# Reordering the weight transfers around the output projection of a two-layer encoder kernel on one Trainium2 core

## Chip, cores and metric

One core of a Trainium2 chip runs the whole program in one launch. The metric is device time in microseconds; the median of a few executions is compared, and one execution was profiled. Engines: TensorE (PE, with its weight loads PEld), VectorE (DVE), ScalarE (ACT), GpSimd (POOL) and SyncE (SP). Transfers from device memory into on-chip memory are issued by SP, in the order of its program, and run on 16 transfer engines.

## The reference

Two layers (DEPTH = 2) over a sequence of 256 tokens of width 1024. Each layer has a mixer, whose merged output goes through w_o, and then a mixture of 16 experts of which each token uses 2, beside a shared expert. Both are scaled, shifted and gated by rows computed from one condition vector c through w_ada ("ada" below).

```python
for l in range(DEPTH):
    mod = silu(c) @ w_ada[l] + b_ada[l]
    sh1, sc1, gt1, sh2, sc2, gt2 = split(mod, 6)
    h = rmsnorm(x, g_mix[l]) * (1 + sc1) + sh1
    x = x + gt1 * mixer(h, ...)        # ends: (sigmoid(ga)*ya + sigmoid(gb)*yb) @ w_o
    h = rmsnorm(x, g_ffn[l]) * (1 + sc2) + sh2
    x = x + gt2 * moe(h, ...)
# moe: router scores choose 2 of 16 experts per token;
# routed = sum_e combine * (silu(h@w_e_gate) * (h@w_e_up)) @ w_e_down
# shared = (silu(h @ w_s_gate) * (h @ w_s_up)) @ w_s_down
```

All data are float32. The weights are read once, 212 MB in all.

## The kernel before

**The ring.** All large weights pass through a ring of five slots of 2 MB (16 KB on each of 128 partitions). The list `chunks` is written out by hand; each entry has its pieces (one DMA each) and the signal that frees its slot. SP goes through the list in order. For entry n it first waits for the signal of entry n - 5, then issues the pieces (line 640). Whatever stands behind a waiting entry in the list waits too. Around the change the list of the first layer is: the last gate half (gb1), two ada slices, w_attn_out, an ada slice of this layer, slice 0 of the next layer's first ada group, `wo0`, `wo1` (the column halves of w_o), slices 1 to 3 of the next layer's ada group, `shared` (w_s_gate and w_s_up in four pieces), and then the experts: `("gu", l, 1, 0)` and `("gu", l, 1, 1)` (gate and up weights of the second pass), the down weights of the first pass, and so on. The second layer has no next layer, so it has no such four ada slices there. The ring slot of `shared` in the first layer is the one that `wo0` had, which is free when the third group of w_o products is done.

**Outside the ring.** The gate and up weights of the first expert pass have no slot: two halves of 2 MB each, `early[0]` and `early[1]`, lie over parts of the work buffer that the mixer has done with. SP loads them on reaching the entries that `EARLY_BEFORE` and `EARLY_TOO_BEFORE` name, after waiting for the last head's q and k to be turned (early[0]) and for the merged mixer output (early[1]). The shared expert's down weights go to `sdown_sb` (1 MB), issued after the entry that the test at line 679 names; in the second layer behind a wait for the first layer's use of them.

**The order on PE.** After the attention heads come the products with w_attn_out, an ada reduction (line 1826), and five groups of w_o products (line 2141): tile 1 with `wo0` and `wo1`, tile 0 with `wo0`, then two half-width groups of tile 0 with `wo1`. Ahead of the last group PE turns (transposes) the normalized tile 1 and waits for the third group's result to be added to x. Then follow a block of the shared expert (line 2154), the ada reduction of the next layer (first layer only), a second shared block, the turning of tile 0, the router (line 2174), and more shared blocks among the router's steps; then the tokens are gathered by expert and the seven expert passes run (lines 2292 and 2321). From the third pass on the experts are taken in an order by load, which SP reads from memory; it can issue those weights only when the order is there.

**The order on VectorE.** `add_gated` adds a group's gated result to x (lines 1468 and 1469), `norm_tile` normalizes a tile (line 1168) with a reciprocal root that GpSimd computes as a power (line 719), `modulate_half` scales and shifts the turned tile (line 1200). In the first layer `scale_rows` (lines 1405 and 1407) stands between them and multiplies the four ada slices of the next layer, two instructions a slice, in an order written by hand:

```python
add_gated(0)
if more: scale_rows(s3, 2, 3)     # waits for ada slice 1
add_gated(1)
if more: scale_rows(s3, 4)        # waits for ada slice 2
...
norm_tile(l, 6, 1)
add_gated(2)
```

Of the kernel before, what the change touches and what calls it, by code (L numbers as in the profile page):

```python
# [58 lines left out]
def trunk(nc, x, c, positions, w_ada, b_ada, g_mix, g_ffn, w_in, conv_w, g_q_a, w_uq, g_kv_a, w_ukv,  # L59
          g_qn, g_kn, w_conv_out, w_attn_out, w_o, w_router, b_router, w_e_gate, w_e_up, w_e_down,  # L60
          w_s_gate, w_s_up, w_s_down, out):
    _, S, D = x.shape
    L = w_in.shape[0]
    CW = w_conv_out.shape[1]
# [56 lines left out]
    with ExitStack() as ctx:  # L121
# [326 lines left out]
        chunks, number = [], {}  # L448
# [40 lines left out]
        def gate_up_pieces(l, i, part_no):  # L489


            n = PASS_EXPERTS[i]
            m = C // n
            first = part_no * m
            step = min(m, 4)
            return [(2 * C, (2 * k + g) * m + q - first, 0,
                     expert_rows(w, l, i, k, q // 4, slice(q % 4, q % 4 + step)))
                    for k in range(n) for g, w in enumerate((w_e_gate, w_e_up)) for q in range(first, first + m, step)]
# [57 lines left out]
                if i:  # L556
                    down_chunks(l, i - 1)

        EARLY_BEFORE = lambda l: ("wo0", l)
        EARLY_TOO_BEFORE = lambda l: ("shared", l)  # L560

        def slot(key, k):

# [39 lines left out]
        def _(sp):  # L603
# [4 lines left out]
            def load_further_extras(l):  # L608

                listed = sp.value_load(n_extras[0:1, 0:1], min_val=0, max_val=EXTRAS)  # L610
                before = sp.value_load(passes_before[0:1, 0:1], min_val=0, max_val=L * ITERS)
                first = number["down", l, STEPS - 1, 1] - 2
                slots = [ring[:, (first + k) % RING, :] for k in range(3)]
                with sp.If(listed > 0):
                    with sp.Fori(0, ITERS) as j:
                        with sp.If(listed > 2 * j):

                            sp.wait_ge(*down_psum(l, 2 * STEPS))
                            for k in range(2):
                                e = listed_expert(2 * j + k)  # L620
                                dst = slots[k].rearrange("p (k n) -> p k n", k=2 * C)
                                for g, w in enumerate((w_e_gate, w_e_up)):
                                    for h in range(2):
                                        at = g * C + 4 * h
                                        sp.dma_start(dst[:, at:at + 4, :], feature_rows_of(w, l, e, h)) \
                                            .then_inc(x_loaded_w.sem, 16)
                                dst = slots[2].rearrange("p (k n) -> p k n", k=2 * FC)
                                sp.dma_start(dst[:, k * FC:(k + 1) * FC, :],
                                             w_e_down[l, bass.ds(e, 1)].rearrange("e (c p) n -> p (e c) n", p=P)) \
                                    .then_inc(x_loaded_w.sem, 16)  # L630

                            sp.wait_ge(x_free.sem, j + before + 1)
                            sp.sem_inc(x_slots_free.sem, 1)

            def load(slot_at, pieces, signalled):
                for rows, a, at, src, *own in pieces:
                    if callable(src):
                        src = src(experts)
                    dst = slot_at.rearrange("p (k n) -> p k n", k=rows)[:, a:a + src.shape[1], at:at + src.shape[2]]
                    sp.dma_start(dst, src).then_inc((own[0] if own else signalled).sem, 16)  # L640

            experts = {}
            for n, (pieces, _) in enumerate(chunks):
                for l in range(L):
                    for i in range(FIXED_PASSES, STEPS):
                        if n == number["gu", l, i, 0]:
                            if i == FIXED_PASSES:
                                sp.wait_ge(*order_ready(l))
                            experts[i] = [sp.value_load(place_i[0:1, e:e + 1], min_val=0, max_val=E - 1)
                                          for e in range(FIRST[i], FIRST[i + 1])]  # L650
                    if n == number["down", l, STEPS - 1, 1] + 2:
                        sp.wait_ge(*extras_ready(l))
                        load_further_extras(l)
                if n == 0:
                    for t in range(T):
                        sp.dma_start(x_sb[:, t, :], x[0, t * P:(t + 1) * P, :]).then_inc(x_loaded[t].sem, 16)
                for l in range(L):
                    if n == number[EARLY_BEFORE(l)]:

                        sp.wait_ge(*qkT_psum(l, NH))  # L660
                        load(early[0], gate_up_pieces(l, 0, 0), early_loaded[0])
                    if n == number[EARLY_TOO_BEFORE(l)]:

                        sp.wait_ge(*merged_ready(l, 4))
                        load(early[1], gate_up_pieces(l, 0, 1), early_loaded[1])
                if n >= RING:

                    sp.wait_ge(*chunks[n - RING][1])
                load(ring[:, n % RING, :], pieces, slot_loaded[n % RING])
                if n == 0:  # L670
                    sp.wait_ge(params_loaded.sem, 16 * 6)
                for l in range(L):
                    if n == (number["cc", l] if l else number["first", 3]):

                        if l:
                            sp.wait_ge(*moe_psum(l - 1))
                        sp.dma_start(uq_sb, w_uq[l].rearrange("(c p) n -> p c n", p=P)).then_inc(latw_loaded.sem, 16)
                        sp.dma_start(ukv_sb, w_ukv[l]).then_inc(latw_loaded.sem, 16)
                    if n == number["shared", l]:

                        if l:
                            sp.wait_ge(*s_down_psum(l - 1))
                        sp.dma_start(sdown_sb[:, :, :], w_s_down[l].rearrange("(c p) n -> p c n", p=P)) \
                            .then_inc(sdown_loaded.sem, 16)
# [66 lines left out]
        def _(act):  # L751
# [52 lines left out]
            def square_mixed(l):  # L804

                for n, (row, first, width, _) in enumerate(WO_GROUPS):
                    act.wait_ge(*mix_added(l, n + 1))
                    square(row, first, width, first // (BANK // 2) // 2 + (n == 4)).then_inc(mix_squares.sem, 1)
                    if n == 2:
                        act.wait_ge(*gain_ready(l, 2))  # L810
                        for q in range(C):
                            if q % 2 == 0:
                                act.wait_ge(*xnT_first(l, q // 2 + 1))
                            a = q % 2 * S + P
                            ins = nc.scalar.activation(hT[:, q, P:2 * P], psum[:, 3 + q // 2, a:a + P], ACT.Identity,
                                                       bias=sh_of(l, 1)[:, q:q + 1], scale=gain[:, l % 2, 1, q:q + 1])
                        ins.then_inc(hT_first.sem, 1)
# [1630 lines left out]
```

## Time and profile before

| | us |
|---|---|
| median of 3 runs | 712.97 |
| lowest and highest | 712.35, 713.04 |
| the profiled execution's own time | 712.4 |
| its span, first to last instruction | 710.7 |
| busy: PE, PEld, DVE, ACT, POOL | 679.2, 463.7, 387.2, 153.3, 36.6 |

PE is busy for 96% of the span, at a mean granted clock of 0.992 of full speed. The transfer engines moved 213.81 MB, a mean of 301 GB/s over the span. Times in the rows below are microseconds from the start of the span, the first column the start and the second how long.

### The profile page before, as it was taken

How to read it: one execution, taken by the hardware profiler on the slowest of the kernel's cores; microseconds unless marked ns; L12 is line 12 of the kernel's file. 1: busy time of each engine (PE TensorE's matmuls, PEld its weight loads, DVE VectorE, ACT ScalarE, POOL GpSimd, SP SyncE). 2: the span in 40 equal slices, each digit the busy share in tenths (PEclk: the TensorE clock that was granted, in tenths of full speed). 3: DMA queues.
4: the chain of work that ended last, by engine and by line, in shares of the span. 5: the costliest groups of instructions: out<-in, count | busy, mean ns of one | idle time of the engine just before them, and what ended most of it. 6: DMA issues, size and time to landing. Idle time of an engine off the chain costs nothing.

```text
span 710.7 us, 9075 instructions
## 1 busy us (share of the span) xinstructions
PE 679.2 (96%) x3341; PEld 463.7 (65%) x3341; DVE 387.2 (54%) x789; ACT 153.3 (22%) x368; POOL 36.6 (5%) x35
## 2 busy tenths in 40 slices
PE   6999999999898999999889999999999999999996
PEld 4788788887746844534357878888875685553442
DVE  3665085856868855256451033776664376424835
ACT  3002322223002313211131122123310212321111
POOL 1000030020021000000000001100200000000000
PEclk8899999999999999999999999999999999999999
DMA  9999544686999799999999333368896917999994
GB/s 319 364 378 378 217 160 138 244 341 255 401 403 408 281 321 349 389 373 389 390 393 391 116 136 119 119 236 330 347 344 234 411 51 245 346 383 379 394 389 173
DMA packets 81623, 213.81 MB, mean 301 GB/s; under 512 B 7390, under 2 KB 16676, under 8 KB 76456
## 3 DMA queue, kind: packets, MB, share of 16 engines
q1 hardware_dynamic: 78448, 211.57, 79.2%
q10 hardware_dynamic: 3128, 1.63, 0.9%
q8 instruction: 28, 0.46, 0.3%
q14 instruction: 19, 0.16, 0.1%
HBM read 212.13 MB, written 1.05 MB: 300 GB/s over the span
## 4 chain that ended last, share of the span: by engine, by line
PE 84%; DMA 7%; DVE 3%; ACT 2%; SPq 2%; issue 1%; ACTq 1%; POOL 0%; DVEq 0%; POOLq 0%
PE psum L1870 27%; PE psum L2292 12%; PE psum L2141 7%; PE psum L2321 6%; PE psum L1815 4%; PE psum L1948 4%; PE psum L2154 4%; PE psum L2205 4%; DMA ring<-in_w_e_down 3%; PE psum L2336 3%; DMA ring<-in_w_o 2%; PE psum L2246 2%; SPq L640 2%; PE psum L2100 2%; PE psum L1994 2%; PE psum L1933 2%
## 5 line engine op out<-in xcount | busy, mean ns | idle before, releaser
L1870 PE MATMUL psum<-hT,ring 128*128 128x256 f32 x768 | 169.9, 379 | 0.0
L1870 PEld LDWEIGHTS psum<-hT,ring 128*128 128x128 f32 x768 | 145.7, 190 | 20.5 <-issue 0.8
L2292 PE MATMUL psum<-ring,work 128*32 128x512 f32 (+2 forms) x448 | 85.4, 594 | 3.2 <-DVE work L1607 1.9
L2292 PEld LDWEIGHTS psum<-ring,work 128*32 128x32 f32 (+2 forms) x448 | 29.5, 129 | 56.9 <-issue 53.8
L1870 PE MATMUL psum<-work,ring 128*128 128x256 f32 x256 | 56.2, 380 | 1.9 <-DVE work L1391 1.1
L2141 PE MATMUL psum<-ring,work 128*128 128x512 f32 (+1 forms) x160 | 56.2, 508 | 1.5 <-DMA ring<-in_w_o 1.5
L1870 PEld LDWEIGHTS psum<-work,ring 128*128 128x128 f32 x256 | 48.4, 190 | 10.1 <-DVE work L1391 2.0
L2321 PE MATMUL psum<-ring,work 128*32 128x512 f32 (+2 forms) x256 | 51.3, 597 | 1.5 <-DMA ring<-in_w_e_down 1.5
L1407 DVE SCALAR_TENSOR_TENSOR work<-ring,c_act,work 128x2048 f32<-128x2048 f32 x21 | 49.6, 2361 | 2.2 <-DMA ring<-in_w_ada 1.9
L1815 PE MATMUL psum<-ident,work 128*128 128x128 f32 (+3 forms) x266 | 40.4, 282 | 9.9 <-POOL minus_half L713 2.9
L1815 PEld LDWEIGHTS psum<-ident,work 128*128 128x128 f32 (+3 forms) x266 | 30.4, 141 | 27.4 <-issue 17.4
L2141 PEld LDWEIGHTS psum<-ring,work 128*128 128x128 f32 x160 | 29.9, 190 | 26.7 <-issue 22.8
L1742 DVE SCALAR_TENSOR_TENSOR w_lat<-psum,slot_weight,gate_rows 128x512 f32<-128x512 f32 x28 | 20.9, 748 | 45.8 <-PE psum L2321 45.8
L719 POOL TENSOR_TENSOR rstd<-mean_sq,minus_half 128x1 f32<-128x1 f32 (+2 forms) x14 | 21.3, 1520 | 353.6 <-DVE mean_sq L1151 191.7
L1030 ACT ACTIVATE y_high<-w_lat 128x512 fp32r<-128x512 f32 x28 | 17.7, 631 | 99.5 <-DVE w_lat L1748 99.5
L2321 PEld LDWEIGHTS psum<-ring,work 128*32 128x32 f32 (+2 forms) x256 | 15.9, 129 | 29.2 <-issue 25.6
L1407 DVE SCALAR_TENSOR_TENSOR w_lat<-ring,c_act,w_lat 128x2048 f32<-128x2048 f32 x14 | 33.1, 2368 | 0.2
L1948 PE MATMUL psum<-hT,ring 128*128 128x256 f32 x128 | 32.2, 409 | 1.1 <-ACT hT L842 1.1
L2154 PE MATMUL psum<-hT,ring 128*128 128x128 f32 (+1 forms) x192 | 30.2, 313 | 2.7 <-DMA ring<-in_w_s_up 2.7
L2154 PEld LDWEIGHTS psum<-hT,ring 128*128 128x128 f32 x192 | 26.6, 191 | 6.3 <-DMA ring<-in_w_s_up 3.1
L1707 DVE SCALAR_TENSOR_TENSOR work<-work,psum 128x256 f32<-128x256 f32 x14 | 5.9, 420 | 45.4 <-ACT work L1035 45.4
L1948 PEld LDWEIGHTS psum<-hT,ring 128*128 128x128 f32 x128 | 26.1, 207 | 6.1 <-issue 1.3
(251 smaller groups left out, 788.6 us busy)
## 6 DMA issues: line engine op xcount, KB each, us to landing
ring<-in_w_ada SPq DMA_DIRECT2D x20, 2048.0 KB, 9.3
ring<-in_w_in SPq DMA_DIRECT2D x12, 2048.0 KB, 13.5
ring<-in_w_e_down SPq DMA_DIRECT2D x16, 1024.0 KB, 9.6
ring<-in_w_e_gate SPq DMA_DIRECT2D x64, 256.0 KB, 6.0
ring<-in_w_e_up SPq DMA_DIRECT2D x64, 256.0 KB, 6.3
ring<-in_w_e_down SPq DMA_DIRECT2D x32, 512.0 KB, 10.9
ring<-in_w_e_gate SPq DMA_DIRECT2D x24, 512.0 KB, 7.7
ring<-in_w_e_up SPq DMA_DIRECT2D x24, 512.0 KB, 9.1
```

The source lines that it names most:

```text
L719: gp.tensor_tensor(rstd[:, at], mean_sq[:, at], minus_half[:, at], ALU.pow) \
L1407: ins = nc.vector.scalar_tensor_tensor(out=acc, in0=w[:, k, :], scalar=c_act[:, q, 0:1], in1=acc, op0=ALU.mult, op1=ALU.add)
L1742: nc.vector.scalar_tensor_tensor(out=y[:, at], in0=psum[:, 7 - half, :], scalar=slot_weight[:, i - 1:i], in1=gate_rows[:, 1, at], op0=ALU. ...
L1815: return nc.tensor.transpose(dst, src, ident[0:src.shape[0], 0:src.shape[0]])
L1870: ins = nc.tensor.matmul(psum[:, b, m * S:(m + 1) * S], w[:, q, a + m * P:a + (m + 1) * P], src[:, q, :], start=q == 0, stop=q == k - 1)
L1948: ins = nc.tensor.matmul(psum[:, FIRST_BANK[n], m * S:(m + 1) * S], w[:, k, a + m * P:a + (m + 1) * P], hT[:, q, :], start=q == 0 and m == ...
L2141: ins = nc.tensor.matmul(psum[:, bank, 0:width], merged[:, q, t * P:(t + 1) * P], w[:, q, at:at + width], start=q == 0, stop=q == C - 1)
L2154: ins = nc.tensor.matmul(psum[:, bank, a + at.start:a + at.stop], w_shared[:, m // FC * C + q, m % FC * P:(m % FC + 1) * P], hT[:, q, at], ...
L2205: ins = nc.tensor.matmul(psum[:, bank, 0:at.stop - at.start], part_x[:, t, q * P:(q + 1) * P], onehot[:, t, at], start=start and t == 0, s ...
L2292: ins = nc.tensor.matmul(psum[k * width:(k + 1) * width, 4 + i % 2, :] .rearrange("p (g n) -> p g n", g=2), gathered(q, i * P + k * width, ...
L2321: ins = nc.tensor.matmul(psum[k * width:(k + 1) * width, 7 - half, :], aT[:, q, k * width:(k + 1) * width], w[:, k * FC + q, :], start=q = ...
L2336: ins = nc.tensor.matmul(psum[:, 2 * t + half, :], combT[:, i, t * P:(t + 1) * P], part_y[:, half * BANK:(half + 1) * BANK], start=False, ...
```

## The change

Three places in SP's order of transfers are moved; no instruction is added or dropped on any engine, and no size changes. `early[0]` (behind its wait) is now loaded ahead of `wo1` and so behind `wo0`. `early[1]` (behind its wait) is now loaded ahead of the second pass's first expert weights and so behind `shared`. The shared expert's down weights are now issued right behind the second half of the first gate, `ga1`, in each layer's mixer.

```diff
-        EARLY_BEFORE = lambda l: ("wo0", l)
-        EARLY_TOO_BEFORE = lambda l: ("shared", l)
+        EARLY_BEFORE = lambda l: ("wo1", l)
+        EARLY_TOO_BEFORE = lambda l: ("gu", l, 1, 0)
...
-                    if n == number["shared", l]:
+                    if n == number["ga1", l]:
 
                         if l:
                             sp.wait_ge(*s_down_psum(l - 1))
```

## Rows read from the trace of the kernel before

**Rows 1.** Waits of PE, 170 to 250 us: total, times, longest.

```profile
PE psum L2154 <- DMA ring<-in_w_s_up: 2.7, 1, 2.7
PE psum L2141 <- DMA ring<-in_w_o: 1.5, 1, 1.5
```

**Rows 2.** Timeline of SP's issues, from stretches between 175 and 523 us.

```profile
175.61 0.47 SPq L640 DMA_DIRECT2D work<-in_w_e_gate  x1
...
177.63 0.47 SPq L640 DMA_DIRECT2D ring<-in_w_o  x1
...
180.19 4.94 SPq L640 DMA_DIRECT2D ring<-in_w_o  x1
...
199.57 0.43 SPq L640 DMA_DIRECT2D work<-in_w_e_up  x1
...
215.94 0.33 SPq L640 DMA_DIRECT2D ring<-in_w_s_gate  x1
...
248.63 0.37 SPq L640 DMA_DIRECT2D ring<-in_w_e_gate  x1
...
522.50 1.00 SPq L640 DMA_DIRECT2D ring<-in_w_o  x2
```

**Rows 3.** Issues at 177.63, 180.19, 199.57, 522.50 (two): KB, us to landing.

```profile
ring<-in_w_o SPq DMA_DIRECT2D x1, 2048.0 KB, 16.9
...
ring<-in_w_o SPq DMA_DIRECT2D x1, 2048.0 KB, 19.8
...
work<-in_w_e_up SPq DMA_DIRECT2D x1, 512.0 KB, 21.7
...
ring<-in_w_o SPq DMA_DIRECT2D x1, 2048.0 KB, 7.8
...
ring<-in_w_o SPq DMA_DIRECT2D x1, 2048.0 KB, 14.0
```

**Rows 4.** Timeline of VectorE, 204 to 234 us; in brackets the idle time before.

```profile
204.94 4.74 DVE L1407 SCALAR_TENSOR_TENSOR work<-ring,c_act,work 128x2048 f32<-128x2048 f32 x2 [1.70 <-DMA ring<-in_w_ada]
...
217.28 1.28 DVE L1168 TENSOR_SCALAR work<-x_sb,rstd 128x512 f32<-128x512 f32 x2 [0.56 <-POOL rstd L719]
...
219.19 0.69 DVE L1469 TENSOR_TENSOR x_sb<-x_sb,work 128x512 f32<-128x512 f32 x1
...
223.16 2.35 DVE L1407 SCALAR_TENSOR_TENSOR work<-ring,c_act,work 128x2048 f32<-128x2048 f32 x1
...
228.10 1.32 DVE L1168 TENSOR_SCALAR work<-x_sb,rstd 128x512 f32<-128x512 f32 x2 [0.73 <-POOL rstd L719]
...
232.15 1.37 DVE L1200 TENSOR_SCALAR hT<-psum,gain,mod_cols 128x128 f32<-128x128 f32 x4 [1.92 <-PE psum L1815]
```

**Rows 5.** Timeline of PE, 191 to 229 us, first layer.

```profile
191.97 1.07 PE L1826 MATMUL psum<-w_lat,ones_f 128*32 128x512 f32 x8
194.57 7.13 PE L2141 MATMUL psum<-ring,work 128*128 128x512 f32 x16 [1.54 <-DMA ring<-in_w_o]
...
220.08 3.62 PE L2141 MATMUL psum<-ring,work 128*128 128x256 f32 x16
226.43 2.05 PE L2154 MATMUL psum<-hT,ring 128*128 128x128 f32 x16 [2.73 <-DMA ring<-in_w_s_up]
```

**Rows 6.** Timeline of PE in the same place of the second layer.

```profile
539.27 1.06 PE L1826 MATMUL psum<-work,ones_f 128*32 128x512 f32 x8
540.26 7.13 PE L2141 MATMUL psum<-ring,work 128*128 128x512 f32 x16
...
547.70 17.35 PE L2141 MATMUL psum<-ring,work 128*128 128x512 f32 x48
```

**Rows 7.** Stretches: length, busy time by engine, PE clock, DMA share, GB/s.

```profile
246.00:247.00 1.00, 1.00 (x10) 0.90 (x8) 0.93 (x2) 1.00 (x2) 0.00 (x0) 1.00 0.00 0
80.00:82.00 2.00, 2.00 (x11) 1.76 (x10) 0.00 (x0) 0.87 (x2) 0.00 (x0) 1.00 0.00 0
421.00:432.00 11.00, 11.00 (x48) 8.67 (x46) 0.69 (x1) 2.46 (x3) 0.00 (x0) 1.00 0.00 0
```

**Rows 8.** Timeline of POOL: the two powers of the first layer's second norm.

```profile
214.61 2.56 POOL L719 TENSOR_TENSOR rstd<-mean_sq,minus_half 128x1 f32<-128x1 f32 x1 [15.39 <-DVE mean_sq L1151]
227.51 0.55 POOL L719 TENSOR_TENSOR rstd<-mean_sq,minus_half 128x1 f32<-128x1 f32 x1 [10.34 <-DVE mean_sq L1151]
```

## Prediction, made blind

> **What bounds the kernel now.** I read the page first: TensorE (PE) is the busy engine nearly all the time, so a transfer can only be worth something where PE stands still for it. Then the waits of PE from the end of the first layer's attention to its experts. Two of them are on transfers: 2.73 us on the shared expert's weights and 1.54 us on the first half of w_o [rows 1, 5]. The second layer has neither; its w_o follows the attention without a gap [rows 6]. So the change can gain only in the first layer, between 175 and 250 us, and the two waits together, 4.27 us, are the most that it removes.
>
> Next, SyncE's issues and their landings, which show the order of service. Early half 0 is issued from 175.61, ahead of w_o's halves at 177.63 and 180.19 [rows 2]. These land at 177.63 + 16.9 = 194.5 and 180.19 + 19.8 = 200.0 [rows 2, 3]: one behind the other, 5.5 us for 2 MB. So the queue is full, and a transfer lands 5.5 us earlier for each 2 MB taken from ahead of it. Early half 1, whose last piece is issued at 199.57 and lands 21.7 us later at 221.3, stands the same way ahead of the shared weights. Those are issued only at 215.94, because their ring slot is the one that w_o's first half leaves [rows 2, 3].
>
> Last, VectorE in that stretch, because it does not follow PE's pace there. In the first layer it also scales the next layer's ada slices. It waits 1.70 us until 204.94 for slice 1 to land, and then has hardly a gap until 229.42, the end of the instruction pair begun at 228.10 [rows 4]. Only after that does it wait for PE, 1.92 us, before it modulates the turned tile at 232.15 [rows 4].
>
> **w_o's first half ahead of early half 0.** Its landing loses the early half's 5.5 us: 194.5 - 5.5 = 189.0. PE wants it when the ada reduction is done, at 191.97 + 1.06 = 193.03 [rows 5]. The wait of 1.54 us goes, with 4 us to spare. Next to be late could be w_o's second half. The bytes ahead of it stay the same, so I leave it at 200.0. In the second layer, which has no such wait, the second group of w_o's products starts 547.70 - 539.27 = 8.43 us after the start of the ada reduction [rows 6]; so here at 191.97 + 8.43 = 200.4, 0.4 us after the landing and 1.6 us earlier than now.
>
> I count those 1.6 us as nothing at the end of the w_o groups. VectorE's add of the second group stands behind the two scalings of slice 1, whose landing does not move; so tile 1 is normalized at 217.28 to 218.56 as before [rows 4]. PE must turn that tile ahead of w_o's last group. That group also needs the add whose last half starts at 219.19 and ends at 219.88, on the same VectorE [rows 4]. The last group started at 220.08 [rows 5] and can start at 219.9: 0.2 us of 1.6 survive. The group's end moves from 226.43 - 2.73 = 223.7 to 223.5 [rows 5].
>
> **Shared weights ahead of early half 1.** They still need w_o's slot, which comes free with the third group: 215.94 - 1.6 = 214.3, or 215.94 if nothing moves. In the second layer 2 MB on a nearly empty queue landed 7.8 us after their issue [rows 3]. So they land between 214.3 + 7.8 = 222.1 and 215.94 + 7.8 = 223.7. The ada slices still ahead are out by about 221.3 - 5.5 = 215.8, and so add little. Needed at 223.5: the wait is 0 to 0.2 us, and I take 0. PE starts the shared block 226.43 - 223.5 = 2.9 us earlier.
>
> **What survives of 2.9 us.** PE runs a shared block (226.43 + 2.05 [rows 5]), then the reduction, which needs VectorE's last scaling, 223.16 + 2.35 = 225.51 [rows 4]; that is just where PE now gets to, 223.5 + 2.0. With 1.06 us for the reduction and 2.0 for the second block PE is at 228.6, ready to turn tile 0. But VectorE normalizes that tile from 228.10 to 229.42, on its own pace. Four turns follow its second half, about 0.5 us, so the turned tile is there at about 229.9. VectorE itself is free at 232.15 - 1.92 = 230.23, after its bias add [rows 4]. So the modulation starts at 230.25 in place of 232.15. The gain shrinks to VectorE's wait, **1.9 us**; the other 1.0 us becomes a wait of PE for VectorE. The router, the choice of experts and the gathering follow in a chain from there.
>
> The expert weights chosen by rank are issued from 248.63 [rows 2], and the transfer engines are at rest before that, at 246 to 247 [rows 7]. Both PE and the transfers begin the expert phase 1.9 us earlier, so I pass on all of it; the bounds are 0 and 1.9.
>
> **The moves costed at nothing.** The shared down weights (1 MB, about 2.7 us of the queue) go behind the second gate half of each mixer. The queue is empty at 80 to 82 us in the first layer and at 421 to 432 us in the second [rows 7], which hides them; without that hole they would push the next ada slices back by 2.7 us. Early half 0 lands 5.5 us later, and early half 1 follows the shared weights, at 222.1 + 5.5 = 227.6 (229.2 at worst); both are first read in the expert phase, behind the choice of experts that releases the issue at 248.63. The three experts' transfers behind them start at 227.6 to 229.2; today they start behind shared weights and down weights, at 226.4 + 2.7 = 229.1. In the second layer early half 0 now stands behind w_o's slot wait and in front of its second half. That half lands 5.5 us later: issued right behind the first one's issue at 522.50 it takes 14.0 us today, and so lands near 537, then near 542.5 [rows 2, 3]. PE wants it at 547.70 [rows 6].
>
> **A rule against the change.** Today early half 1 fills the queue while the shared weights wait for their slot; taken away, the queue can stand empty from 215.8 until those flow, up to about 2 us by the bounds above. The Trainium skill, DMA: Bandwidth & Descriptors, Rules for kernel authors, says to issue a transfer early and wait on it late, and both early halves are here issued later than they could be. By that rule the hole is lost time and the result is the slower rival below; by the rows the queue's rest at 246 to 247 swallows it [rows 7].
>
> **Sum.** -1.9 us: the profiled span 710.7 becomes 708.8, its own time 712.4 becomes 710.5. The median of the runs shown, 712.97, lies 0.6 above that profiled time; with the same difference **711.1 us**. Bounds: 0 if the later phases swallow it; -2.9 if VectorE moved with PE from the shared block on; -4.3 if it moved from w_o on.
>
> **Rivals.**
> - *Both waits count in full*: 713.0 - 4.3 = 708.7. PE's waits are real; against it stands VectorE's wait for slice 1 at 204.94, which the order doesn't touch. 5%.
> - *The shared weights land late all the same*, so that the change does little of what it says: up to a landing at 224.3 nothing is lost (PE still turns tile 0 in time); from 224.8 on less than 1.4 us is left, and at 226.4 nothing: 711.6 to 713.0. It needs 9 to 10 us from issue in place of 7.8. 12%.
> - *GpSimd's power for tile 0 is blocked.* That instruction took 0.55 us at 227.51, but 2.56 us at 214.61, when a scaling of VectorE was running [rows 8]. The new path runs through it; at 2.56 the 1.9 are gone: 713.1. Against it: at 227.51 VectorE has nothing to run until the power is done. 4%. The Trainium skill, SBUF — State Buffer, Who interferes with whom, has a VectorE instruction with two SBUF inputs and a GpSimd one that reads SBUF shut each other out for a whole instruction; by that rule the time stays 711.1 as long as nothing is put between.
> - *The expert phase swallows it*, because its transfers set a pace of their own: 712 to 713. Against it: they start from rest. 8%.
> - *Slower: the hole in the queue.* The expert transfers ahead of 248.63 run over. The rest before that would have to be used up: they end before 246 today, the first issue moves to 246.7, so from about 1 us of net delay each further us costs one. At 5 us, 715. The count above gives none. 7%.
>
> **Chances.** My forecast 64%, its own range 710.3 to 711.8. About 0.2%, 1.4 us, is what a measurement of this kernel can tell from no change. Faster is the forecast less the part of its own range that stays within that (5%), and the first rival: 64%. That part and the second, third and fourth rivals make no change, 29% with a point of it given to slower, where the last rival and what I don't see have 8%: 28%. A range of 709.7 to 713.0 leaves out the first rival and the slower one, with tails.
>
> **What would show it.** After: no wait of PE on w_o or on the shared weights in the first layer; VectorE's ada scalings of slices 1 to 3 at unchanged times; VectorE's wait ahead of modulating tile 0 gone and a wait of PE or of the turns for VectorE in its place; the first ranked expert issue near 246.7. I am wrong if slice 1 lands at another time than 204.9, if shared weights land after 224.3, or if the expert phase is not shifted as a block.

## The result and the profile after

| | before | after |
|---|---|---|
| median, 6 executions each, us | 712.66 | 709.94 |
| lowest and highest | 711.63, 713.75 | 708.88, 710.74 |
| the profiled execution's own time | 712.4 | 710.02 |
| its span | 710.7 | 708.2 |

The six executions of before are the three of the table further up and three more. The ratio is 0.9957, with a 95% interval of 0.9944 to 0.9969: 2.2 to 4.0 us less. The forecast was 711.1 and 1.9 us less. The sign, the place and the way of the gain came as forecast; its size did not.

PE's waits of the kernel after, 170 to 250 us (total, times, longest). The two on transfers [rows 1] are gone, and what is left is short and on other engines:

```profile
PE psum L2083 <- ACT work L978: 0.7, 1, 0.7
PE psum L2141 <- DVE x_sb L1469: 0.7, 1, 0.7
...
PE psum L1815 <- DVE work L1168: 0.5, 2, 0.3
```

PE's timeline after, to be laid beside [rows 5]. The first w_o group has no wait, the last one waits 0.67 us for VectorE's add, the shared block starts without a wait, and the turn of tile 0 (229.08) now waits for VectorE:

```profile
193.30 7.13 PE L2141 MATMUL psum<-ring,work 128*128 128x512 f32 x16
...
220.18 3.72 PE L2141 MATMUL psum<-ring,work 128*128 128x256 f32 x16 [0.67 <-DVE x_sb L1469]
223.82 2.02 PE L2154 MATMUL psum<-hT,ring 128*128 128x128 f32 x16
225.81 1.07 PE L1826 MATMUL psum<-work,ones_f 128*32 128x512 f32 x8
...
229.08 1.25 PE L1815 MATMUL psum<-ident,work 128*128 128x128 f32 x8 [0.22 <-DVE work L1168]
```

VectorE's timeline after, to be laid beside [rows 4]. Slice 1 is scaled from 205.39, the norm of tile 0 comes at 228.35, both within 0.5 us of before. Counted from the 78th instruction of PE, which the table below explains, slice 1's scaling starts after 181.42 us before and 181.39 after, so its landing did not move. The modulation has lost its wait of 1.92 us and starts at 230.15:

```profile
205.39 4.74 DVE L1407 SCALAR_TENSOR_TENSOR work<-ring,c_act,work 128x2048 f32<-128x2048 f32 x2 [3.43 <-DMA ring<-in_w_ada]
...
228.35 1.27 DVE L1168 TENSOR_SCALAR work<-x_sb,rstd 128x512 f32<-128x512 f32 x2 [0.73 <-POOL rstd L719]
229.54 0.68 DVE L1180 TENSOR_TENSOR ada_row<-psum,ada_bias 128x512 f32<-128x512 f32 x1
230.15 1.37 DVE L1200 TENSOR_SCALAR hT<-psum,gain,mod_cols 128x128 f32<-128x128 f32 x4
```

The chain of waits after says the same in another way. From slice 1's transfer to the turn of tile 0 it runs through VectorE's scalings and norms, with the two powers on POOL and a step of 0.52 us on ScalarE, and not through PE's products (start, duration, what). In before the same chain ran through the two transfers that PE waited for, w_o's first half (16.90 us from 177.63) and the shared weights (9.12 us from 217.26). The chain after:

```profile
192.41 12.96 DMA ring<-in_w_ada
205.39 2.36 DVE work L1407
...
223.41 2.36 DVE work L1407
...
228.35 0.69 DVE work L1168
229.08 0.45 PE psum L1815 x2
```

SP's issues after, against [rows 2]. The halves of w_o go out at 175.95 and 181.96 and land 13.7 and 18.2 us later, at 189.65 and 200.2 (forecast 189.0 and 200.0). The first ranked expert transfer goes out at 246.63 (forecast 246.7). The down weights, now in the mixer, have SP stand at that one issue for 6.12 us:

```profile
63.28 6.12 SPq L683 DMA_DIRECT2D sdown_sb<-in_w_s_down  x1
...
175.95 0.47 SPq L640 DMA_DIRECT2D ring<-in_w_o  x1
...
181.96 0.66 SPq L640 DMA_DIRECT2D ring<-in_w_o  x1
...
246.63 0.37 SPq L640 DMA_DIRECT2D ring<-in_w_e_gate  x1
```

The hole in the queue came too. Stretches after (length, busy time by engine, PE clock, DMA share, GB/s): 94 and 209 GB/s at 215 to 217, and nothing at all at 245 to 247, so that the rest before the ranked experts is still there, as in [rows 7]:

```profile
215.00:216.00 1.00, 1.00 (x7) 0.87 (x6) 1.00 (x1) 0.00 (x0) 1.00 (x1) 1.00 0.84 94
216.00:217.00 1.00, 1.00 (x6) 0.90 (x5) 0.96 (x1) 0.00 (x0) 1.00 (x1) 1.00 0.55 209
245.00:247.00 2.00, 2.00 (x17) 1.92 (x17) 1.47 (x3) 2.00 (x5) 0.00 (x0) 1.00 0.00 0
```

The second layer, where early half 0 now stands ahead of w_o's second half, has no wait of PE on a transfer between 500 and 600 us, before or after.

**A clock of our own.** Executions of one and the same kernel do not reach the same place at the same time: PE's 78th instruction, in the first layer's ada work, starts between 22.50 and 25.37 us in the profiles of this study. So the table below, worked out from the traces, counts from that instruction on. "Modulation" is the start of VectorE's modulation of tile 0 (line 1200, first layer), and the last column goes from there to PE's last instruction. It is used by the experiments; the kernels are named there.

| profiled execution | own time | 78th PE instr. at | to the modulation | from it to PE's end |
|---|---|---|---|---|
| before | 712.4 | 23.52 | 208.63 | 473.20 |
| before, second profile | 712.21 | 24.22 | 208.53 | 472.41 |
| before, third profile | 715.14 | 25.37 | 210.11 | 472.61 |
| only w_o first | 714.91 | 23.92 | 210.31 | 473.63 |
| only down moved | 713.73 | 23.76 | 210.16 | 472.67 |
| only shared first | 710.18 | 23.96 | 206.39 | 472.78 |
| after | 710.02 | 24.00 | 206.16 | 472.72 |
| after again | 710.16 | 23.92 | 206.50 | 472.70 |
| early half 0 behind the slices | 707.78 | 22.73 | 204.99 | 472.91 |
| down ahead of slice 1 | 714.15 | 24.08 | 210.82 | 472.11 |
| kept busy | 713.35 | 23.73 | 208.43 | 474.05 |
| kept busy, second profile | 711.25 | 22.50 | 208.51 | 473.19 |
| kept busy, third profile | 713.85 | 24.22 | 208.96 | 473.62 |

### The profile page after: what moved, and what is told of

The parts are those of the page before. It is cut to its first block, busy times and chain, and to the rows that moved or that the text cites. A ratio compares the mean times of both kernels' runs of the same rounds, so it can differ in the third digit from the quotient of the medians.

```text
span 708.2 us, 9075 instructions
## 1 busy us (share of the span) xinstructions
PE 680.8 (96%) x3341; PEld 463.7 (65%) x3341; DVE 387.1 (55%) x789; ACT 153.5 (22%) x368; POOL 36.6 (5%) x35
## 4 chain that ended last, share of the span: by engine, by line
PE 83%; DVE 5%; DMA 5%; ACT 2%; issue 2%; SPq 1%; POOL 1%; ACTq 1%; DVEq 0%; POOLq 0%
PE psum L1870 29%; PE psum L2292 12%; PE psum L2321 6%; PE psum L1815 5%; PE psum L1948 4%; PE psum L2205 4%; PE psum L2141 4%; PE psum L2154 4%; DMA ring<-in_w_e_down 3%; PE psum L2336 3%; DVE work L1407 2%; PE psum L2246 2%; DMA ring<-in_w_ada 2%; PE psum L2100 2%; PE psum L1994 2%; PE psum L1933 2%
```

## Experiments: the three moves one by one

The theory: the stretch is set by VectorE, which starts when ada slice 1 lands, and a wait of PE counts only for what VectorE does not hide. The first rival: PE's two waits count in full, each by itself. Four kernels ran on one chip; the kernel before had a median of 713.36 there (34 executions, 710.62 to 715.29).

**Only w_o's first half moved.**

```diff
-        EARLY_BEFORE = lambda l: ("wo0", l)
+        EARLY_BEFORE = lambda l: ("wo1", l)
```

> Only w_o's first half goes ahead of early half 0. VectorE-pace theory: the 1.54 us wait on w_o goes, but VectorE still waits for ada slice 1, so PE reaches the shared block only 0.2 us earlier, the shared weights land at 226.3 us as before behind early half 1, and PE's wait for them grows from 2.7 to about 2.9 us. Time against the kernel before: -0.3 to +0.3 us. Rival, each wait of PE counts in full: -1.5 us.

Measured: 713.21 us (712.12 to 714.97, 12 executions), ratio 1.0002, 0.9989 to 1.0016. PE's wait on w_o is gone, and PE gives the time back at once: it waits for VectorE at the last group and 2.93 us on the shared weights. PE's timeline of this kernel:

```profile
220.25 3.72 PE L2141 MATMUL psum<-ring,work 128*128 128x256 f32 x16 [0.67 <-DVE x_sb L1469]
...
226.91 3.07 PE L2154 MATMUL psum<-hT,ring 128*128 128x128 f32 x16 [2.93 <-DMA ring<-in_w_s_up]
```

So this move alone is worth nothing, and the rival's 1.5 us for it falls. The third w_o group is done earlier here, and the shared weights are issued at 214.58 in place of 215.94; PE gets them at 226.91 all the same, 226.43 before. An earlier issue moved nothing as long as early half 1 stood ahead of them. But because PE waits for them here too, this run alone can't tell VectorE's pace from their landing; the next one, beside the whole change, can.

**Only the shared weights moved ahead of early half 1.**

```diff
-        EARLY_TOO_BEFORE = lambda l: ("shared", l)
+        EARLY_TOO_BEFORE = lambda l: ("gu", l, 1, 0)
```

> Only the shared weights go ahead of early half 1; w_o's first half stays behind early half 0 and PE keeps its wait of 1.5 us for it. VectorE-pace theory: that wait is free, and the whole of the change's gain is here: the modulation of tile 0 starts 1.9 to 2.3 us earlier than in the kernel before, time -1.9 to -2.7 us, the same as the whole change within 0.5 us. Rival, each wait counts in full: only its own 2.7 less w_o's 1.5 are gained against the whole change, that is the whole change stays 1.5 us ahead of this kernel.

Measured: 709.95 us (709.23 to 710.68, 11 executions), ratio 0.9958, 0.9944 to 0.9972: the whole of the gain, and at 3.4 us more than the 1.9 to 2.7 expected. PE still waits 1.6 us for w_o here, and the shared block starts without a wait. PE's wait on w_o and the shared block in this kernel's profile:

```profile
PE psum L2141 <- DMA ring<-in_w_o: 1.6, 1, 1.6
```

```profile
224.02 2.02 PE L2154 MATMUL psum<-hT,ring 128*128 128x128 f32 x16
```

**Only the shared down weights moved.**

```diff
-                    if n == number["shared", l]:
+                    if n == number["ga1", l]:
```

> Only the shared expert's down weights move to the gates. Theory: nothing, within 0.3 us, as they now lie in holes of the queue on both sides. Rival, the half microsecond that the whole change gained in the two expert phases beyond the shift comes from here, since 1 MB less is queued ahead of the experts: -0.5 us, with the waits on the last expert transfers shorter.

Measured: 713.22 us (712.15 to 714.36, 12 executions), ratio 1.0003, 0.9988 to 1.0018. Both of PE's waits are there as before. The move costs nothing and gives nothing.

**The whole change again, beside them.**

> The whole change once more. Theory: -2.3 us at the modulation of tile 0, and what comes beyond it in the expert phases (0.2 and 0.3 us in the first profile) is chance of the transfers: it changes from run to run by some tenths, so that the total is -2.0 to -2.7. Rival, the expert phases gain in a lasting way: -2.7 or more, and the same two steps of 0.2 and 0.3 in this profile.

Measured: 709.96 us (708.94 to 711.64, 12 executions), ratio 0.996, 0.9947 to 0.9974. The whole change is worth what its second part is worth alone. In neither of these two kernels does PE wait for the shared weights; one has the wait of 1.6 us on w_o and the other has not, and their medians are 709.95 and 709.96. So that wait is hidden, and the first rival falls. The 3.4 us are again more than the theory's 2.0 to 2.7. The rival named a lasting gain in the expert phases; the last column of the table has 472.72 and 472.70 for the two profiles of after and 472.41 to 473.20 for the three of before, so it isn't seen there.

## Experiments: moving the landing of slice 1

If VectorE's pace sets the stretch, then slice 1's landing has to move the end in either direction, with PE's transfers left in time. Three kernels ran on another chip, with the kernel before at 713.48 (23 executions, 711.38 to 715.03); the third is in the next section.

**Earlier: the whole change, and early half 0 behind the slices.** Its 2 MB no longer stand ahead of slice 1.

```diff
-        EARLY_BEFORE = lambda l: ("wo1", l)
+        EARLY_BEFORE = lambda l: ("shared", l)
```

> The whole change, with early half 0 put behind ada slice 3 (ahead of the shared weights) in place of ahead of w_o's second half. Theory, ada slice 1's landing sets VectorE's pace: slice 1 has 2 MB less ahead of it and lands at 200 us, as soon as 7.6 us from its issue at 192.4 allow; VectorE scales it from 202 in place of 205.4, normalizes tile 1 about 2.5 us earlier, and the modulation of tile 0 starts 1.0 to 2.0 us earlier than in the changed kernel: -3.7 to -4.7 us against the kernel before. Rival, PE's waits on transfers were the bound and are gone: the same time as the changed kernel, -2.8 us.

Measured: 708.11 us (707.78 to 708.41, 5 executions), ratio 0.9924, 0.991 to 0.9937, which beats both kernels. VectorE's timeline: slice 1 is there before VectorE is, at 200.61 in place of 205.39, and VectorE now waits for PE instead, 1.27 us at an add and 1.16 us ahead of the modulation. PE again waits 0.85 us on the shared weights (second block, PE's timeline):

```profile
200.61 4.73 DVE L1407 SCALAR_TENSOR_TENSOR work<-ring,c_act,work 128x2048 f32<-128x2048 f32 x2
206.61 0.69 DVE L1468 TENSOR_TENSOR work<-psum,gate_rows 128x512 f32<-128x512 f32 x1 [1.27 <-PE psum L2141]
...
227.72 1.37 DVE L1200 TENSOR_SCALAR hT<-psum,gain,mod_cols 128x128 f32<-128x128 f32 x4 [1.16 <-PE psum L1815]
```

```profile
222.00 2.05 PE L2154 MATMUL psum<-hT,ring 128*128 128x128 f32 x16 [0.85 <-DMA ring<-in_w_s_up]
```

Counted from the 78th instruction, slice 1's scaling starts 3.5 to 3.8 us earlier than in the two profiles of after, and the modulation 1.2 to 1.5 us. Then PE and the shared weights are the bound again. The medians differ by 1.85 us, on different chips. Against the kernel before on the same chip it is 5.4 us, more than the 3.7 to 4.7 expected.

**Later: the whole change, with the shared down weights ahead of slice 1.**

```diff
-                    if n == number["ga1", l]:
+                    if n == number["wo1", l]:
```

> The whole change, with the shared down weights (1 MB) issued behind w_o's second half, which puts them ahead of ada slice 1. Theory: slice 1 lands 2.6 us later, at 208, and VectorE's chain with it; tile 0 is modulated 2.4 to 2.7 us later than in the changed kernel, so that hardly anything of the gain against the kernel before is left: -0.6 to +0.3 us. Rival, only a late landing that PE itself waits for costs: the shared weights land 0 to 2.6 us later than 222.6, PE waits for them 0 to 1.5 us, and -1.3 to -2.8 us of the gain remain.

Measured: 714.46 us (713.55 to 715.13, 12 executions), ratio 1.0012, 1.0004 to 1.0021. One transfer of 1 MB in the wrong place takes away the whole gain and some more: 1.0 us over before, where -0.6 to +0.3 was expected. SP stands 8.03 us at its issue, VectorE waits 7.14 us for slice 1 until 209.17, and PE waits 3.85 us for the norm of tile 1. The issue on SP, VectorE's row and PE's rows, from three timelines of this kernel:

```profile
182.93 8.03 SPq L683 DMA_DIRECT2D sdown_sb<-in_w_s_down  x1
```

```profile
209.17 4.74 DVE L1407 SCALAR_TENSOR_TENSOR work<-ring,c_act,work 128x2048 f32<-128x2048 f32 x2 [7.14 <-DMA ring<-in_w_ada]
```

```profile
222.01 1.94 PE L1815 MATMUL psum<-ident,work 128*128 128x128 f32 x8 [3.85 <-DVE work L1168]
...
223.84 5.61 PE L2141 MATMUL psum<-ring,work 128*128 128x256 f32 x16
```

The last w_o group takes 5.61 us in place of 3.72, because PE runs it at half its clock. In the stretch below the number behind POOL's busy time is the granted clock as a share of 2.4 GHz: 0.50. By the 78th instruction slice 1 is scaled 3.7 us later than in the first profile of after (2.6 were expected), tile 0 is normalized 3.6 us later, and the modulation comes 4.7 us later, because it now waits 1.01 us for turns that PE reaches late. So the landing explains about 3.6 us of it and the half clock the other 1.1. That leads to the last question.

```profile
223.00:225.00 2.00, 2.00 (x8) 1.53 (x7) 1.97 (x3) 1.18 (x4) 0.00 (x0) 0.50 1.05 418
```

## Experiments: why the gain was larger than the sum

The profiles of two of the three single moves, w_o's and the down weights', show something that the profile of before, on which the sum was made, does not: right behind PE's wait on the shared weights the granted clock is at half, 1.2 in place of 2.4 GHz. The same stretch with only w_o's half moved, and then of before:

```profile
228.00:229.00 1.00, 1.00 (x7) 1.00 (x6) 0.59 (x1) 0.00 (x0) 0.38 (x1) 0.50 1.00 393
```

```profile
228.00:229.00 1.00, 1.00 (x13) 0.44 (x11) 0.90 (x2) 0.00 (x0) 0.06 (x1) 1.00 0.99 397
```

The theory: in some executions the wait of PE that the change removes costs its own length and a stretch at half clock behind it. Outside the first 25 us no profile of before, of after or of the single moves has such a stretch anywhere else up to 700 us. The rival: the executions of before differ elsewhere, and the larger gain has another cause.

**PE kept busy in the wait.** The kernel before with 18 small matmuls (turns of the identity, results unused) between the last w_o group and the shared block.

```diff
+                if l + 1 < L:
+                    keep_busy(18, 7)
                 pe.wait_ge(*loaded(("shared", l)))
```

> The kernel before, with 18 idle turns on PE (about 2.3 us) ahead of its wait for the shared weights in the first layer; nothing else moves and the results are the same. Theory of the clock: in some executions the granted clock falls to half for 3.4 us right behind that wait (two of three profiles with the wait show it, 1.7 us later at the end of the shared blocks); with the filler it doesn't fall, and the median is 0.3 to 1.2 us below that of the kernel before, with fewer times above 714. Rival, the clock's fall is not tied to that wait: no change, within 0.3 us, and some profiles still show it there.

Measured: 713.43 us (710.53 to 714.69, 12 executions), ratio 0.9997, 0.9983 to 1.0011. The wait is filled, 0.76 us of it are left, and the modulation comes no earlier, 208.43 after the 78th instruction, which is the time of before at full clock (208.53 and 208.63 in the table) and right for either theory. Its profile has no half clock there, and yet the median did not fall by the 0.3 to 1.2 us expected. This speaks for the rival, or against the experiment: four more profiled executions, two of either kernel, were to tell.

**The kernel before and the one kept busy, two more profiles each.** No further edit. They ran on another chip, where an unprofiled execution of before took 713.08 us.

> The kernel before, unchanged, one more profiled execution. It asks where its executions differ (710.6 to 715.3 us in 34 runs). Theory: an execution over 713.5 us has the granted clock at 1.2 GHz for 3 to 4 us right behind the wait of 2.7 us on the shared weights, and turns tile 0 about 1.7 us later after the shared block (6.6 us behind its start in place of 4.9); one near 712 has not. Rival: the executions differ in other places, the clock levels of the first 25 us or the waits on expert weights, and the stretch from the shared block to the turn takes 4.9 us in all.

> The kernel before, unchanged, again: same two theories. Theory: a time over 713.5 us goes with the half clock behind the wait on the shared weights, and a time near 712 with none. Rival: no such order, the difference between the executions lies elsewhere.

> The kernel before with PE kept busy in the wait on the shared weights, one more profiled execution; its median did not move although its first profile had no half clock there. Theory: never a half clock between 223 and 235 us, and then what makes it as slow as the kernel before is another stretch, which this profile names. Rival: the half clock comes there all the same, because 0.76 us of the wait is left.

> As the look before it: no half clock between 223 and 235 us by the theory, one there by the rival. Times between 712 and 714.7 us are expected of either.

Measured: 712.21 and 715.14 for before, 711.25 and 713.85 for the one kept busy. The times for before are as its theory has them; 711.25 lies below the 712 to 714.7 expected of the other. The wait on the shared weights was nearly the same in both profiles of before, 2.75 and 2.91 us. PE's timeline of the first and then of the second: after the wait the first turns tile 0 4.87 us behind the start of the block, the second 6.43 us.

```profile
227.03 2.05 PE L2154 MATMUL psum<-hT,ring 128*128 128x128 f32 x16 [2.75 <-DMA ring<-in_w_s_up]
229.01 1.07 PE L1826 MATMUL psum<-work,ones_f 128*32 128x512 f32 x8
...
231.90 1.04 PE L1815 MATMUL psum<-ident,work 128*128 128x128 f32 x8
```

```profile
228.19 2.71 PE L2154 MATMUL psum<-hT,ring 128*128 128x128 f32 x16 [2.91 <-DMA ring<-in_w_s_up]
230.83 1.94 PE L1826 MATMUL psum<-work,ones_f 128*32 128x512 f32 x8
...
234.62 1.04 PE L1815 MATMUL psum<-ident,work 128*128 128x128 f32 x8
```

The stretches of the second show why. The granted clock is full while PE stands idle at 227 to 228 and in the first part of the block, half at 230 to 232. In the first of the two the same place has 1.00 (second block).

```profile
227.00:228.00 1.00, 0.00 (x0) 0.00 (x0) 0.90 (x4) 0.00 (x0) 0.00 (x0) 1.00 1.05 422
228.00:229.00 1.00, 0.81 (x7) 0.81 (x8) 0.41 (x2) 0.51 (x2) 0.00 (x0) 1.00 1.02 406
229.00:230.00 1.00, 1.00 (x9) 1.00 (x8) 0.28 (x1) 0.00 (x0) 0.55 (x1) 0.70 1.00 397
230.00:231.00 1.00, 1.00 (x9) 0.78 (x11) 0.99 (x2) 0.00 (x0) 0.00 (x0) 0.50 1.03 414
231.00:232.00 1.00, 1.00 (x8) 0.03 (x4) 0.00 (x0) 0.00 (x0) 0.00 (x0) 0.50 1.06 422
```

```profile
230.00:231.00 1.00, 1.00 (x12) 0.99 (x9) 0.72 (x2) 0.00 (x0) 0.00 (x0) 1.00 1.03 410
```

The Trainium skill, TensorE: Matmul & The Clock Gate, HAM oscillation, says that a wait on a DMA between groups of matmuls can send PE back to the lower clock for the group behind it. The rows above agree where the clock fell; they also show the same wait, within 0.2 us, without a fall.

What follows, from the table of the first section. Five profiles have the wait of 2.7 to 2.9 us: the three of before, and two of the single moves. Three of them have the half clock behind it, and reach the modulation after 210.11 to 210.31 us; the other two after 208.53 and 208.63. So it costs 1.6 us where it comes. None of the three profiles of after and of only the shared weights moved has it, nor the one with 0.85 us left of the wait, nor any of the three kept busy, which have 0.76 to 1.07 us of it left.

The theory holds for what one execution does. Of the difference of 2.9 us between the last two profiles of before 1.6 us are this stretch, and 1.15 us from the first 25 us, where the rival has its part. That the wait makes the clock fall is read from these counts: the fall comes behind it or not at all, but why it comes in one execution and not in the next is not shown. That it is also what makes the measured difference of the medians as large as it is stays a count of five profiles. The one kept busy should then have been faster by 1.6 us in three executions of five, about 1.0 us, less 0.7 us that its profiles lose behind the modulation: they take 473.19 to 474.05 us there, a mean of 473.62, against 472.90 in the five. In two of the three 0.51 and 1.11 us come in at the second layer's first turns, where PE stands still 0.30 and 0.89 us behind the fourth; why, and whether it belongs to this kernel or to chance, is not shown. So some 0.3 us of gain would be left, and its interval holds that as well as none. One thing stands against the clock as the whole account. The 12 executions of the kernel kept busy spread over 4.2 us (710.53 to 714.69), as widely as those of before beside them (711.38 to 715.03), while 12 of after and 11 of only the shared weights moved spread over 2.7 and 1.5 us. If the half clock made the spread of before, the kernel whose three profiles lack it should be narrower. So how much of the gain beyond 2.2 us is the clock's stays open.

## Why the prediction was right in direction and short in size

Two terms of the sum failed: the 1.9 us at the modulation, which took the time of VectorE's bias add for fixed and PE's wait at its length alone, and the 0.6 us by which the profile was carried over to a median. The steps in their order:

- *w_o's first half earlier, and worth nothing.* Right: the wait went, the last w_o group started at 220.18 in place of 220.08 (0.4 us earlier counted from the 78th instruction, 0.2 forecast), and the move alone gave a ratio of 1.0002.
- *Shared weights in time.* Right: no wait, the shared block at 223.82 against 223.5 forecast (3.1 us earlier than before counted from the 78th instruction, 2.9 forecast). The rival of a late landing did not come.
- *VectorE's pace decides what survives.* Right, and shown from both sides by the landing of slice 1.
- *1.9 us at the modulation.* Mis-sized. The three profiles of after and of only the shared weights moved reach it after 206.16, 206.50 and 206.39 us, a mean of 206.35; the two of before at full clock after 208.58: 2.23 us. The step had VectorE free at 230.23 "after its bias add", and took that time for VectorE's own pace, which the order of transfers doesn't touch. It is not: the bias add (line 1180) waits for PE's ada reduction. In before the reduction ended at 228.41 + 1.06 = 229.47, just behind the norm that ended at 229.42 [rows 4], and the bias add followed at 229.54. The rows of PE and VectorE in before, and then VectorE's in the third profile of before, where PE is at half clock and the wait is long enough to be listed:

```profile
228.41 1.06 PE L1826 MATMUL psum<-work,ones_f 128*32 128x512 f32 x8
229.54 0.69 DVE L1180 TENSOR_TENSOR ada_row<-psum,ada_bias 128x512 f32<-128x512 f32 x1
```

```profile
232.83 0.69 DVE L1180 TENSOR_TENSOR ada_row<-psum,ada_bias 128x512 f32<-128x512 f32 x1 [1.85 <-PE psum L1826]
```

  From the start of the norm's second half to the bias add it is 0.83 us in the two profiles of before at full clock and 0.60 in the other three: 0.23 us more to gain. From the bias add to the modulation it is 2.61 us against 0.62, the 1.9 of the sum and 0.1.
- *The other 1.0 us becomes a wait of PE for VectorE.* Partly. In the times of the two traces the shared block came 2.6 us earlier and the modulation 2.0, so 0.6 us were lost that way. The turn of tile 0 starts 5.26 us behind the shared block in place of 4.86, with 0.22 us of idle time ahead of it, and its parts spread over 1.25 us in place of 1.04.
- *The median as the profile's time plus 0.6.* Wrong, and the larger part of the miss. After's own profiled time is 0.08 above its median, before's was 0.57 below it. Of the 711.1 - 709.94 = 1.16 us, 0.65 are these two differences and the remaining 0.5 is the difference of the profiled times, 2.38 in place of 1.9. That 2.38 is of one pair of executions; the means above make it 2.23. The sum was made on an execution at full clock, and so it priced PE's wait at its length alone. Where the half clock follows the wait, the change removes 210.19 - 206.35 = 3.84 us. Between 2.23 and 3.84 lie the measured 2.7 and, against the 34 executions, 3.4 us; how the median divides between the two is the open point of the section above.
- *The expert phase as one block.* Right for its start. From the modulation to an instruction of PE some 29 us later, in the first expert pass, each of the thirteen profiles has 29.38 to 29.41 us, so all that is gained at the modulation arrives there. Behind that the executions differ by up to 1.9 us (last column of the table), for kernels with the change and without: means of 472.73 in the three profiles without the wait and 472.90 in the five with it.
- *GpSimd's power.* Right: 2.56 us at 214.85 beside a scaling and 0.56 us at 227.76, as in [rows 8]:

```profile
214.85 2.56 POOL L719 TENSOR_TENSOR rstd<-mean_sq,minus_half 128x1 f32<-128x1 f32 x1 [15.29 <-DVE mean_sq L1151]
227.76 0.56 POOL L719 TENSOR_TENSOR rstd<-mean_sq,minus_half 128x1 f32<-128x1 f32 x1 [10.34 <-DVE mean_sq L1151]
```

- *The hole in the queue and the rule to issue early.* The hole came and cost nothing that shows. The Trainium skill, DMA: Bandwidth & Descriptors, Rules for kernel authors, says to issue early and wait late. Here the runs decide the other way: two transfers of 2 MB that are first read in the expert phase, from about 250 us on, were issued early and stood ahead of others that were needed sooner; issuing them later gained 3.4 us with early half 1 alone, and with early half 0 behind the slices some 1.9 us more, on another chip.

## What to carry to other kernels

In a queue that is full, the order is the schedule: put first what the slowest chain waits for, and find that chain by asking for each wait of the busy engine what it would wait for next. Here it was VectorE: its pace decided that PE's wait of 1.5 us counted for nothing and most of the one of 2.7 us counted, and the next gain lay in ada slice 1, a transfer that PE never waits for. Look at the profile of more than one execution before pricing a wait of PE: what it costs may lie behind it, in the clock.

## What the hardware showed that was not expected

- The same wait of PE, 2.7 to 2.9 us, is followed by about 3 us at half the clock in three profiles of five and by none in two. Behind the wait of 3.85 us in the kernel with the down weights ahead of slice 1 the clock was at half too, from within the wait on.
- The first 25 us differ by up to 2.9 us between executions, in kernels that are the same up to there, with the granted clock. Stretches of the third and then of the second profile of before: 0.50 and 0.54 of full clock against 0.80 and 0.66. The 78th instruction starts 1.15 us later in the third.

```profile
15.00:20.00 5.00, 3.57 (x19) 1.78 (x8) 0.53 (x3) 0.80 (x2) 0.00 (x0) 0.50 1.09 359
20.00:25.00 5.00, 4.56 (x12) 3.73 (x13) 4.93 (x14) 0.36 (x1) 0.00 (x0) 0.54 1.04 399
```

```profile
15.00:20.00 5.00, 3.12 (x21) 1.34 (x14) 0.87 (x3) 1.16 (x2) 0.00 (x0) 0.80 1.09 355
20.00:25.00 5.00, 5.00 (x17) 4.10 (x16) 4.82 (x14) 0.00 (x0) 0.00 (x0) 0.66 1.05 398
```

- One issue can hold SP for 6 to 8 us: 6.12 and 8.03 us for the 1 MB of down weights in two places, 0.49 us in before. In the second place it held nothing up, as the next slices wait for their slots: they were issued at 192.48, and at 192.41 in after.
